# Drawing a mixer's attention steps together, moving rope and norm 1 products to GpSimd, and reordering weight pieces in a hybrid decoder block

## The edit

Nothing of what is computed changes. The lists change: attention steps cost 1.9 instead of 2.2 and output projection steps 1.4 instead of 2.2, `MSPAN` is 0.783 and `TM` is now taken from a later chunk's list; the feed-forward's product stands in the step of its silu. Rope's first product and its sum, norm 1's four products and the two carry copies of the mixer's convolution go from VectorE to GpSimd; rope takes turns in two pairs of buffers. In the first chunk the modulation pieces (`ada` 2 to 5), the output weights and the first four up weights are staged earlier, inside the mixer, and the down weights among the up weights; these have two bfloat16 buffers of their own (`wd_ob`) instead of borrowing up-weight buffers, and there are four staging buffers instead of five.

```diff
@@ -24,10 +24,10 @@
 NA1 = 3
 NWD = 8
 DNB = 4
-NSG = 5
+NSG = 4
 A_KIND = ["q", "q", "q", "q", "k"] + ["xs", "gb", "gc"] * 4
 DELTA = 0.10
-MSPAN = 0.84
+MSPAN = 0.783
@@ -46,8 +46,11 @@
     yield from (("ada", 2, kc) for kc in range(8))
     yield from (("wo", kc, 0) for kc in range(8))
     yield from (("ada", v, kc) for v in (3, 4, 5) for kc in range(8))
-    yield from (("wup", j, h) for j in range(NJ) for h in range(2))
-    yield from (("wdn", j, 0) for j in range(NJ))
+    yield from (("wup", j, h) for j in range(4) for h in range(2))
+    for t in range(NJ):
+        if 0 < t < NJ - 3:
+            yield from (("wup", t + 3, h) for h in range(2))
+        yield "wdn", t, 0
 
 
 UNITS = list(weight_units())
@@ -89,21 +92,40 @@
             yield "win", t
         if c == 0 and t % 2 == 0 and t < 16:
             yield from pieces("win", t // 2 + 1)
+        if c == 0 and t >= 14:
+            yield list(pieces("ada", 2))[t - 14]
         yield None, 2.2
-    yield from staged(5, ["rope_mm", "rope_ev"], 1.8)
+    if c == 0:
+        yield "ada", 2
+        yield "gev", 0
+    k = 0
+    for st in staged(5, ["rope_mm", "rope_ev"], 1.8):
+        yield st
+        if c == 0 and st[0] is None and k < 8:
+            yield from pieces("wo", k)
+            yield from pieces("wo", k + 1)
+            k += 2
     yield "css", 0
     yield None, 1.2
     yield "rcs", 0
     yield None, 1.2
+    late = []
     if c == 0:
-        yield from pieces("ada", 2)
-        yield "ada", 2
-        yield "gev", 0
-    for k, st in enumerate(staged(4, ["sc", "pv", "anorm", "ayn", "atr", "aev"], 2.2)):
+        p3, p4, p5 = [list(pieces("ada", v)) for v in (3, 4, 5)]
+        w = [x for j in range(4) for x in pieces("wup", j)]
+        late = (p3 + p4[:4] + [("ada", 3)] + p4[4:] + p5[:4] + [("ada", 4), ("mod", 1)] + p5[4:] + w[:4]
+                + [("ada", 5), ("gev", 1)] + w[4:])
+    for st in staged(4, ["sc", "pv", "anorm", "ayn", "atr", "aev"], 1.9):
         yield st
-        if c == 0 and k % 4 == 3 and k < 32:
-            yield from pieces("wo", k // 4)
-    yield from staged(8, ["wo", "wo_ev"], 2.2)
+        if st[0] is None:
+            yield from late[:2]
+            late = late[2:]
+    for st in staged(8, ["wo", "wo_ev"], 1.4):
+        yield st
+        if st[0] is None:
+            yield from late[:2]
+            late = late[2:]
+    yield from late
     yield "sq2", 0
     yield None, 2.0
     yield "rstd2", 0
@@ -111,31 +133,11 @@
     for i in range(4):
         yield "xn2", i
         yield None, 1.2
-    if c == 0:
-        for i in range(4):
-            yield "tr2", i
-        for v in (3, 4):
-            yield from pieces("ada", v)
-            yield "ada", v
-        yield "mod", 1
-        for i in range(4):
-            yield "ev2", i
-        yield from pieces("ada", 5)
-        yield "ada", 5
-        yield "gev", 1
-    else:
-        yield from staged(4, ["tr2", "ev2"], 2.2)
+    yield from staged(4, ["tr2", "ev2"], 2.2)
 
 
 def ffn_order(c):
-    if c == 0:
-        yield from pieces("wup", 0)
-        yield from pieces("wup", 1)
-    for t in range(NJ + 3):
-        if t >= 3:
-            yield "mul", t - 3
-        if c == 0 and t + 2 < NJ:
-            yield from pieces("wup", t + 2)
+    for t in range(NJ + 2):
         if t < NJ:
             yield "gate", t
         if t in (1, 2):
@@ -145,12 +147,14 @@
             yield "conv", t - 1
         if 2 <= t < NJ + 2:
             yield "silu", t - 2
+            yield "mul", t - 2
+        if c == 0 and 0 < t < NJ - 3:
+            yield from pieces("wup", t + 3)
+        if c == 0 and t < NJ:
+            yield from pieces("wdn", t)
         yield None, 3.6 if 0 < t < NJ else 1.8 if t <= NJ else 0.5
     for ph in range(2):
         for j in range(0, NJ, DNB):
-            if c == 0 and ph == 0:
-                for jw in range(j + 4 if j else 0, min(j + 8, NJ)):
-                    yield from pieces("wdn", jw)
             yield "dn", ph * NJ + j
             yield None, 1.1 * min(DNB, NJ - j)
         for tt in range(4):
@@ -172,7 +176,7 @@
     ffn = [(n, c, i) for c in range(NCH) for n, i in ffn_order(c)]
     mix = [(n, c, i) for c in range(1, NCH) for n, i in mixer_order(c)]
     TF = sum(i for n, i in ffn_order(0) if n is None)
-    TM = sum(i for n, i in mixer_order(0) if n is None)
+    TM = sum(i for n, i in mixer_order(1) if n is None)
     tf = tm = 0.0
     fi = mi = 0
@@ -451,7 +456,7 @@
             if kind == "wo":
                 return Wo_sb[:, p, :]
             if kind == "wdn":
-                return wd_half(p).rearrange("p k n -> p (k n)")
+                return wd_ob[p % 2][:]
             buf = wsi[p % NWI] if kind == "win" else wsu[p % NWU]
             return buf[:, 4 * h:4 * h + 4, :].rearrange("p k n -> p (k n)")
 
...
@@ -854,14 +856,11 @@
                     nv += 2
                     e.tensor_scalar(out=rr[:], in0=rr[:], scalar1=3.1415925, scalar2=-3.1415925, op0=ALU.min,
                                     op1=ALU.max).then_inc(s_rr, 1)
-                elif n in ("xn1", "xn2"):
-                    w = int(n == "xn2")
+                elif n == "xn2":
                     if i == 0:
-                        e.wait_ge(s_rstd[w], c + 1)
-                    if i == 0 and n == "xn1" and c > 0:
-                        e.wait_ge(*filled(("tr2", c - 1, 3)))
-                    e.tensor_scalar(out=xn[i], in0=xin[slot][:, i, :], scalar1=rs_y[:, 4 * w + i:4 * w + i + 1],
-                                    scalar2=None, op0=ALU.mult).then_inc(s_xn, 1)
+                        e.wait_ge(s_rstd[1], c + 1)
+                    e.tensor_scalar(out=xn[i], in0=xin[slot][:, i, :], scalar1=rs_y[:, 4 + i:5 + i],
+                                    scalar2=None, op0=ALU.mult).then_inc(s_xn[1], 1)
                 elif n == "win_ev" and i >= 17:
                     key = ("win", c, i)
                     b, _ = uses[key]
@@ -874,16 +873,15 @@
                     cc = (i - 5) // 3
                     s2 = cc % 2
                     bc = bcol[:, i:i + 1]
-                    e.wait_ge(v_seq, nv)
-                    e.tensor_copy(out=ub[s2][:, 0:2], in_=ucar[:, cc, :])
                     e.wait_ge(*filled(key))
                     e.wait_ge(*freed(("win", c, i - 1)))
                     if 4 * c + cc >= 2:
                         e.wait_ge(s_c0, 4 * c + cc - 1)
+                        e.wait_ge(s_uout, 4 * c + cc - 1)
+                    e.wait_ge(v_seq, nv)
                     e.scalar_tensor_tensor(out=ub[s2][:, 2:T + 2], in0=ps[b][:, :], scalar=bc, in1=xs_sb[s2][:],
                                            op0=ALU.add, op1=ALU.mult).then_inc(ps_free[b], 1)
-                    e.wait_ge(*freed(key))
-                    e.tensor_copy(out=ucar[:, cc, :], in_=ub[s2][:, T:T + 2])
+                    e.wait_ge(s_uin, 4 * c + cc + 1)
                     e.wait_ge(s_c0, 4 * c + cc + 1)
                     e.scalar_tensor_tensor(out=cbuf[s2][:], in0=ub[s2][:, 1:T + 1], scalar=cw[:, cc * 3 + 1:cc * 3 + 2],
                                            in1=cbuf[s2][:], op0=ALU.mult, op1=ALU.add).then_inc(v_seq, 1)
@@ -904,19 +902,11 @@
                     b, _ = uses[key]
                     if i == 0:
                         e.wait_ge(s_trig, c + 1)
-                    if 5 * c + i > 0:
-                        e.wait_ge(s_qk, 5 * c + i)
-                    e.wait_ge(*freed(("win", c, i)))
-                    e.tensor_tensor(out=t1[:], in0=qkraw[:, i, :], in1=cosT[:], op=ALU.mult)
                     e.wait_ge(*filled(key))
-                    e.tensor_tensor(out=t2[:], in0=ps[b][:, :], in1=sinT[:], op=ALU.mult).then_inc(ps_free[b], 1)
-                    e.wait_ge(*freed(key))
-                    if i < 4:
-                        e.tensor_tensor(out=qr[:, i, :], in0=t1[:], in1=t2[:], op=ALU.add).then_inc(s_qk, 1)
-                    else:
-                        e.tensor_tensor(out=kz[sK][0][0:64, :], in0=t1[0:64, :], in1=t2[0:64, :], op=ALU.add)
-                        e.tensor_tensor(out=kz[sK][1][64:128, :], in0=t1[64:128, :], in1=t2[64:128, :],
-                                        op=ALU.add).then_inc(s_qk, 1)
+                    if i >= 2:
+                        e.wait_ge(s_qk, 5 * c + i - 1)
+                    e.tensor_tensor(out=(t2 if i % 2 == 0 else cbuf[0])[:], in0=ps[b][:, :], in1=sinT[:],
+                                    op=ALU.mult).then_inc(ps_free[b], 1)
                 elif n == "css":
                     b, _ = uses[(n, c, 0)]
                     e.wait_ge(*filled((n, c, 0)))
@@ -1045,12 +1034,54 @@
                     e.wait_ge(s_fixc, 2 * c + 1)
                     e.tensor_tensor(out=gfix[:, :, 0:1], in0=gfix[:, :, 0:1], in1=gtmp[:], op=ALU.add).then_inc(s_fixc, 1)
                     e.wait_ge(s_fixc, 2 * c + 2)
+                elif n == "xn1":
+                    if i == 0:
+                        e.wait_ge(s_rstd[0], c + 1)
```

(85 more changed lines are left out.)

## The computation

```python
mod = silu(c) @ ada_w + ada_b;  sh1, sc1, g1, sh2, sc2, g2 = split(mod, 6)   # c: (8, 1024)
h = rms_norm(x, norm1_g) * (1 + sc1) + sh1           # x: (8, 8192, 1024) float32
q, k, v, gb, gc, xs = split(h @ w_in + b_in)         # 512, 128, 128, 512, 512, 512 columns
q, k = rope(q, positions), rope(k, positions)
y_attn = sliding_window_attention(q, k, v, sinks)    # 8 query heads, 2 key heads, window 128
y_conv = gc * causal_dwconv3(gb * xs, conv_w)
y = concat(rms_norm(y_attn), rms_norm(y_conv))
x = x + g1 * (y @ w_o)
h = rms_norm(x, norm2_g) * (1 + sc2) + sh2
gate, val = split(h @ w_up)                          # 2 x 2816 columns
f = silu(causal_dwconv3(gate, ffn_conv_w, ffn_conv_b)) * val
x = x + g2 * (f @ w_down)
return rms_norm(x, final_norm_g)
```

## The kernel as it stood

| what | before |
|---|---|
| median of three runs | 3614.58 us |
| profiled execution, its time and span | 3612.04 us, 3610.5 us |
| TensorE matmul busy | 2964.1 us (82%) |
| VectorE, ScalarE, GpSimd busy | 1680.3, 1335.6, 423.1 us |
| mean granted TensorE clock of the eight cores | 0.928 to 0.934 |
| TensorE's busy tenths in slices 1 to 8 of 40 | 2 4 4 7 4 6 8 8 |
| TensorE in the first 560 us: waits for `sb_wdn` in the down projection | 74.0 us, 8 times |
| the same: waits for modulation pieces of `ada` 2 to 5 rounded by GpSimd | 21.6, 12.8 and 12.2 us |
| GpSimd rounding one staged piece (1024 columns) | 1.05 us |
| VectorE, each of rope's products and sums (512 columns) | 0.68 to 0.69 us |
| VectorE, each norm product of norm 1 or 2 (1024 columns) | 0.75 us |

### Profiler output for the unedited kernel

One profiled execution on the slowest core, in us unless ns is written; L12 is line 12 of the kernel. 1 busy time (PEld: TensorE's weight loads), 2 busy tenths in 40 slices (PEclk: granted clock), 3 DMA queues, 4 the chain that ended last, 5 costly groups with the idle time before them and its releaser, 6 DMA issues.

```text
span 3610.5 us, 51780 instructions; the slowest of 8 cores (3585.5 to 3610.5 us)
## 1 busy us (share of the span) xinstructions
PE 2964.1 (82%) x15588; PEld 1358.6 (38%) x15588; DVE 1680.3 (47%) x2791; ACT 1335.6 (37%) x2499; POOL 423.1 (12%) x861
## 2 busy tenths in 40 slices
PE   2447468889898888989888898979888898988887
PEld 1223223434344343434434343434434343443443
DVE  1424524545354554545455454535445453545543
ACT  2213124343342534334353434434343433435331
POOL 3244111010100000000000001010010101000000
PEclk9769789999999999999999999999999999999998
DMA  7679544334242433434243443424343342434333
GB/s 225 199 235 287 199 137 149 118 131 149 94 157 92 157 116 132 143 116 142 88 161 111 138 138 122 141 77 172 105 146 124 133 147 86 167 93 155 112 123 114
DMA packets 216265, 508.18 MB, mean 141 GB/s; under 512 B 24768, under 2 KB 115392, under 8 KB 216000
## 3 DMA queue, kind: packets, MB, share of 16 engines
q1 hardware_dynamic: 199792, 445.11, 38.3%
q0 software_dynamic: 16208, 59.78, 4.4%
HBM read 449.22 MB, written 55.57 MB: 140 GB/s over the span
## 4 chain that ended last, share of the span: by engine, by line
PE 61%; DVE 12%; issue 10%; ACT 8%; DMA 6%; POOL 2%; DVEq 1%; SPq 0%; ACTq 0%; POOLq 0%
PE ps L634 25%; PE ps L649 14%; PE ps L552 11%; PE ps L618 6%; ACT sb_pT L743 2%; ACT sb_hTf L713 2%; DMA sb_stg<-ada_w 2%; DVE sb_t L912 1%; PE ps L581 1%; DVE sb_a1b L969 1%; DVE sb_fT L980 1%; DMA sb_wdn<-wdn_bf 1%; DMA sb_stg<-w_up_l 1%; PE ps L584 1%; ACT sb_cbuf L683 1%
## 5 line engine op out<-in xcount | busy, mean ns | idle before, releaser
L634 PE MATMUL ps<-sb_hTf,sb_wsu 128*128 128x512 bf16 x5632 | 1327.3, 391 | 251.8 <-ACT sb_hTf L713 138.8
L634 PEld LDWEIGHTS ps<-sb_hTf,sb_wsu 128*128 128x128 bf16 x5632 | 554.2, 100 | 962.1 <-issue 373.3
L649 PE MATMUL ps<-sb_wdn,sb_fT 128*128 128x512 bf16 x2816 | 670.1, 393 | 101.0 <-DMA sb_wdn<-wdn_bf 74.0
L969 DVE SCALAR_TENSOR_TENSOR sb_a1b<-ps,sb_fcw,sb_a1b 128x511 f32<-128x511 f32 x352 | 263.2, 748 | 560.4 <-ACT sb_gcar L771 560.1
L552 PE MATMUL ps<-sb_hTm,sb_wsi 128*128 128x512 bf16 x2176 | 498.4, 382 | 23.3 <-DMA sb_wsi<-ws_bf 12.7
L649 PEld LDWEIGHTS ps<-sb_wdn,sb_fT 128*128 128x128 bf16 x2816 | 281.4, 101 | 462.5 <-issue 166.5
L767 ACT ACTIVATE sb_a1b<-ps,sb_fcb,sb_fcw 128x512 f32<-128x512 f32 x352 | 272.5, 774 | 337.2 <-PE ps L634 323.0
L552 PEld LDWEIGHTS ps<-sb_hTm,sb_wsi 128*128 128x128 bf16 x2176 | 213.5, 98 | 286.5 <-issue 35.1
L973 DVE SCALAR_TENSOR_TENSOR sb_a1b<-ps,sb_fcw,sb_a1b 128x510 f32<-128x510 f32 x352 | 263.5, 749 | 37.9 <-DVE sb_a1b L969 1.4
L1034 POOL TENSOR_TENSOR sb_a1b<-sb_a1b,sb_gfix 128x2 f32<-128x2 f32 x330 | 79.6, 241 | 1519.8 <-DVE sb_a1b L973 1519.8
L777 ACT ACTIVATE sb_a1b<-sb_a1b 128x512 f32<-128x512 f32 x352 | 223.0, 633 | 61.1 <-POOL sb_a1b L1034 58.4
(11 more groups left out here) (116 smaller groups left out, 2320.5 us busy)
## 6 DMA issues: line engine op xcount, KB each, us to landing
sb_wsu<-ws_bf SPq DMA_DIRECT2D x330, 512.0 KB, 3.5
sb_wdn<-wdn_bf SPq DMA_DIRECT2D x704, 128.0 KB, 2.2
sb_wsi<-ws_bf SPq DMA_DIRECT2D x135, 512.0 KB, 4.4
sb_xin<-x SPq DMA_DIRECT2D x32, 1024.0 KB, 7.2
out<-sb_xin POOLq DMA_DIRECT2D x32, 1024.0 KB, 5.3
sb_stg<-ada_w SPq DMA_DIRECT2D x48, 512.0 KB, 7.3
sb_stg<-w_up_l SPq DMA_DIRECT2D x44, 512.0 KB, 11.0
ws_bf<-sb_wsu POOLq DMA_DIRECT2D x22, 512.0 KB, 9.0
```

The lines of the kernel that those rows point to most:

```text
L634: ins = e.matmul(p[:, :], lhsT=wsu[k % NWU][:, kc, off:off + 128], rhs=hTf[:, kc, :], start=kc == 0, stop=kc == 7)
L649: ins = e.matmul(ps[tt][:, :], lhsT=fT[:, j, tt * 128:(tt + 1) * 128], rhs=wdn[k % NWD], start=j == 0, stop=j == NJ - 1)
L969: e.scalar_tensor_tensor(out=a1[:, 1:T], in0=ps[b][:, 0:T - 1], scalar=fcw[:, i * 3 + 1:i * 3 + 2], in1=a1[:, 1:T], op0=ALU.mult, op1=ALU. ...
```

## Measured

The edit cost 5.2% of the run time.

The changed kernel takes 3804.36 us (median of four runs) against 3614.58 us before; the ratio is 1.0524, interval 1.0484 to 1.0563. It is 5% slower.

The account below looks back on a forecast made before the run. TensorE was taken to set the pace after the first stage, with the first chunk paced by weights. 3614 less 45 at the hand-overs and 75 in the first chunk gave about 3495 us, range 3420 to 3565.

Parts of the forecast that it names:

- 45 us gained where one chunk hands over to the next: Hand-overs over 15 chunks: about 60 us gained, perhaps 1 us per chunk added, about 2 us per chunk lost; net about 45.
- 75 us in the first chunk: First chunk, paced by weights: 75 us counted as gained out of 121 us of waits.
- slower norm 1: Every chunk: norm 1 named as a cost, inside about 2 us per chunk, with no size of its own.
- a lump of 2 us a chunk: Cost per chunk: rope's ten GpSimd operations at about 1 us each, slower norm 1, less spare work between attention steps.
- the tighter attention: Between attention steps: less spare work, a cost inside about 2 us per chunk, with no size of its own.
- The prediction's own way to a slower kernel: GpSimd falls behind in rope, holding up VectorE and the gates: 9 us more per chunk, about 3630 us; slower had chance 0.04.
- the 4 us: Each hand-over: first gate convolution about 4 us sooner, of 12 us waited; most of the rest becomes longer wait on it.
- Rope on GpSimd: Every chunk: ten operations at about 1 us each in a shorter slot, a cost inside about 2 us per chunk.
- 121 us of waits for down weights and modulation pieces: First chunk: TensorE waits 74 us for down weights and 46.6 us for later modulation pieces, which can go under attention.

## Looking back

### Why the prediction was wrong

The forecast was 3495 us (3420 to 3565): 45 us gained where one chunk hands over to the next, 75 us in the first chunk. Measured were 3804 us.

**The main cause is norm 1's four products on GpSimd.** One takes 2.84 us there and 0.75 us on VectorE. With these products alone put back on VectorE the changed kernel fell from 3804.4 to 3636.1 us; moved alone into the kernel before, they raised it from 3614.8 to 3736 us. The prediction had the direction ("slower norm 1") but gave it no price of its own: it stood in a lump of 2 us a chunk with rope and the tighter attention, and the only GpSimd price behind that lump was a copy of 1024 columns at 1.05 us. That term is the step that failed: putting norm 1 back gives 9.0 us a chunk and 44 us in the first on the slowest cores (9.9 and 33 by the means of the eight). The prediction's own way to a slower kernel was GpSimd too, but through rope, holding up VectorE; it was norm 1, holding up TensorE. The timeline after the change shows its products back to back:

```profile
2144.77 8.50 POOL L1042 TENSOR_SCALAR sb_pT<-sb_xin,sb_rs_y 128x1024 bf16<-128x1024 f32 x3
...
2153.25 0.19 POOL L1023 TENSOR_TENSOR sb_a1b<-sb_a1b,sb_gfix 128x2 f32<-128x2 f32 x1
2153.42 2.83 POOL L1042 TENSOR_SCALAR sb_pT<-sb_xin,sb_rs_y 128x1024 bf16<-128x1024 f32 x1
2156.50 1.86 PE L537 MATMUL ps<-sb_ident_b,sb_pT 128*128 128x128 bf16 x16 [8.31 <-POOL sb_pT L1042]
```

Four products last 11.3 us instead of 3.0; the feed-forward's two-column carry sum (line 1023) stands in the same queue between them. TensorE waits 8.31 us for the transposes' input, and the next 16 transposes and 16 matmuls take 2.4 us more than at the full clock. From the end of the down projection to these transposes it is 51.3 us, and 45.0 with norm 1 on VectorE; the 6.3 us between them and the 2.4 make 8.7 of the 9.0. The granted clock's mean falls with it, from about 0.93 to 0.91 of 2.4 GHz, and returns to 0.93 when norm 1 does.

The Trainium skill's GPSIMD Engine Reference (Engine selection) calls one-input elementwise work on that engine "roughly line-rate" and two-input work about twice as slow as VectorE's. The copy comes near that (1.05 us for 1024 columns, against 0.68 for VectorE's cast of that shape), and rope's two-input operations agree (1.16 to 1.27 us for 512 columns against 0.68 to 0.69). The one-input product with a factor per partition does not: 2.84 us against 0.75. The measurement decides.

**The wait at the hand-over was exchanged, as predicted, but even the 4 us were not kept.** The prediction counted 4 of 12 us a chunk, since the first convolution stands behind the final norm on VectorE. TensorE's waits show the exchange: norm 2's output 138.8 to 3.3 us, the convolution 44.6 to 160.6. With norm 1 back on VectorE, the stretch from the end of the down projection to the next mixer's first transposes takes 45.0 us (1999.67 to 2044.71); before it took 47.2 (2009.28 to 2056.45), of which 2.0 are transposes that now run earlier. The two stretches, norm 1 back first, then before the change:

```profile
1999.67 5.34 PE L635 MATMUL ps<-sb_hTf,sb_wsu 128*128 128x512 bf16 x24
...
2012.63 9.55 PE L635 MATMUL ps<-sb_hTf,sb_wsu 128*128 128x512 bf16 x32 [7.62 <-DVE sb_a1b L966]
...
2024.84 5.12 PE L635 MATMUL ps<-sb_hTf,sb_wsu 128*128 128x512 bf16 x16 [2.65 <-DMA sb_wsu<-ws_bf]
...
2044.71 1.05 PE L537 MATMUL ps<-sb_ident_b,sb_pT 128*128 128x128 bf16 x16 [1.85 <-DVE sb_pT L865]
```

```profile
2009.28 1.95 PE L536 MATMUL ps<-sb_ident_b,sb_pT 128*128 128x128 bf16 x32
...
2035.64 3.61 PE L634 MATMUL ps<-sb_hTf,sb_wsu 128*128 128x512 bf16 x16 [0.66 <-DMA sb_wsu<-ws_bf]
...
2056.45 0.61 PE L536 MATMUL ps<-sb_ident_b,sb_pT 128*128 128x128 bf16 x8
```

The first convolution did come sooner, 12.8 us after the end of the down projection instead of 17.5; 2.0 of that are the moved transposes. The trace shows one thing that eats the gain: SyncE loads the next up weights behind the next x, and that load waits for the store of the finished chunk, so TensorE waits 2.65 us for up weights (`sb_wsu`) where it waited 0.66. That link was read, not tested.

**The denser pace costs time in the down projection stage, which the prediction hardly priced.** Put back to the old pace, with norm 1 on VectorE, a chunk falls from 212.9 to 208.2 us and the kernel from 3636 to 3596 us; the new pace alone makes the kernel before 2.9% slower. What is left of the change without the pace and norm 1 is worth some 0.5% (ratio 0.9949), where 3.3% was forecast for the whole. In one chunk with norm 1 on VectorE TensorE's waits in that stage sum to 13.4 us against 9.0 before, and the granted clock is 0.92 of full against 0.96. The stretches, before and with norm 1 on VectorE:

```profile
2142.00:2218.00 76.00, 67.09 (x375) 30.28 (x374) 30.08 (x60) 20.30 (x38) 7.58 (x16) 0.96 0.29 85
```

```profile
2130.00:2214.00 84.00, 70.41 (x384) 31.47 (x383) 22.03 (x48) 25.95 (x47) 14.80 (x23) 0.92 0.25 73
```

8 us more for the same projection and attention and 2 us of transposes. TensorE's waits for exponentials are no longer than before (4.5 against 4.6 us); those for the normalised output (2.6 against 0.7), the feed-forward's last product (2.7 against 1.9) and an eviction (1.7 against none) are, and steps behind them run partly at the lower of the clock's two levels (1.2 GHz): the 16 matmuls after the normalised output take 5.50 us, 3.62 at the full clock. With the old pace put back the wait for the normalised output falls from 40.3 to 16.2 us in all (15.8 before). That fewer down projection matmuls now stand between the attention steps is read from the lists; no run shows it to be the reason.

**Rope on GpSimd was priced as a cost and is none at this pace.** Putting it back on VectorE changed the kernel by nothing that helps (1.0557 against 1.0524), and with norm 1 also on VectorE it made it 16 us slower. Its operations do hold up the last carry sum, so that TensorE waits 2.7 us a chunk for the last product (1.9 before); but with rope and norm 1 on VectorE the same place waits 3.5 us for the convolution (49.3 us over 14 chunks).

**The first chunk: the waits went as predicted, most of the time did not, and norm 1 erased the rest.** The prediction took 75 us off it, of 121 us of waits for down weights and modulation pieces. With norm 1 on VectorE those waits did go: 74.0 to 5.6 us for the down weights, 46.6 to 12.4 for the pieces. But the first final norm starts at 508.0 us instead of 552.9, 45 us sooner, or 35 by the means of the eight cores (510.0 against 544.6); 3.2 us of that are squares that stood behind the last matmul before and no longer do. Some 12 us of it, the 3.2 among them, belong to the denser pace and not to the weights: with the old pace put back too the chunk ends at 521.8 us (mean of cores 4 to 7), and the new pace alone took the kernel before from 544.6 to 531.8. That leaves about 23 us for the weights' new order and whatever else of the change acts there; the order was not run alone. TensorE's waits with norm 1 back, in the first 508 us:

```profile
PE ps L553 <- DMA sb_wsi<-ws_bf: 27.0, 6, 11.4
PE ps L635 <- DVE sb_a1b L966: 18.0, 5, 4.8
...
PE ps L650 <- DMA sb_wdn<-wdn_bf: 5.6, 2, 5.3
```

In place of the waits that went, those for projection weights (`sb_wsi`) grew from 12.4 to 27.0 us and those for the convolution from 2.0 to 18.0. In the changed kernel norm 1 on GpSimd eats all of the gain: the first projection starts at 87.8 instead of 74.0 us, since the weight pieces are rounded behind the products, and the second chunk's transposes wait 14.9 us.

### What to carry to other kernels

Price an operation that moves to another engine by the same operation on that engine, not by a neighbour: a copy's time told nothing of a product by a per-partition factor. Where no row shows it, let the range hold two or three times the nearest price, and ask what stands behind it in that engine's queue. A wait of one engine on another is worth only the distance to the next wait of the same chain: here 138.8 us of waits for norm 2's output went, and 116 came back at the first convolution.

### What the hardware showed that was not expected

GpSimd's product of 128 x 1024 float32 by a factor per partition, written as bfloat16, took 2832 to 2864 ns in all 64 instances on the slowest core, 3.8 times VectorE's median of 748 ns and 2.7 times GpSimd's own copy of that width and those types. Three in a row took 8.50 us, so it is not only how a span is drawn. Nor does it depend on VectorE: 47 of the 64 ran with no VectorE instruction beside them and took 2835 to 2855 ns. Why it is that slow (the factor read from memory, or the operation itself) was not tried.
